# Modulation weights read one feed-forward block earlier, their partition sums placed inside low-rank attention

**Profiler page.** One profiled execution on the slowest core, in us unless ns is written; L12 is line 12 of the kernel. 1 busy time (PEld: TensorE's weight loads), 2 busy tenths in 40 slices (PEclk: granted clock), 3 DMA queues, 4 the chain that ended last, 5 costly groups with the idle time before them and its releaser, 6 DMA issues. The chain is left out here.

```text
span 2891.5 us, 32776 instructions
## 1 busy us (share of the span) xinstructions
PE 2702.1 (93%) x12786; PEld 2192.7 (76%) x12786; DVE 1628.2 (56%) x2323; ACT 729.7 (25%) x1339; POOL 794.1 (27%) x808
## 2 busy tenths in 40 slices
PE   6999999999999999999999899899999988759994
PEld 5888887777778888888888689788888777646663
DVE  4334468888744333565455556555455455556766
ACT  2101125555511101111011245321011144322323
POOL 1111121111112112121111278521112225234543
PEclk9999999999999999999999999999999899979997
DMA  4434432222123333344354400044354352149995
GB/s 134 146 102 140 135 90 73 66 66 70 55 82 96 97 99 95 95 133 144 109 150 119 137 1 1 16 131 144 109 148 124 52 77 41 30 160 329 383 396 229
DMA packets 465356, 347.22 MB, mean 120 GB/s; under 512 B 31970, under 2 KB 413747, under 8 KB 464947
## 3 DMA queue, kind: packets, MB, share of 16 engines
q1 hardware_dynamic: 429208, 270.12, 32.3%
q10 hardware_dynamic: 33690, 66.62, 6.6%
q0 software_dynamic: 2304, 8.39, 0.8%
HBM read 314.67 MB, written 30.41 MB: 119 GB/s over the span
## 5 line engine op out<-in xcount | busy, mean ns | idle before, releaser
L225 POOL TENSOR_SCALAR w_hi<-w_lo_exact 128x1024 fp32r<-128x1024 f32 x369 | 407.4, 1104 | 1751.4 <-DMA w_lo_exact<-in_ffn_w_gate 408.1
L240 PE MATMUL bank<-h_hi,w_hi 128*128 128x512 f32 x1992 | 790.1, 397 | 23.9 <-DVE h_lo L352 6.0
L242 PE MATMUL bank<-h_hi,w_lo 128*128 128x512 f32 x1992 | 778.2, 391 | 0.0
L241 PE MATMUL bank<-h_lo,w_hi 128*128 128x512 f32 x1992 | 778.1, 391 | 0.0
L232 DVE TENSOR_TENSOR w_lo<-w_lo_exact,w_hi 128x1024 fp32r<-128x1024 f32 x369 | 456.7, 1239 | 142.7 <-POOL w_hi L225 141.7
L240 PEld LDWEIGHTS bank<-h_hi,w_hi 128*128 128x128 f32 x1992 | 376.0, 189 | 112.6 <-issue 18.4
L241 PEld LDWEIGHTS bank<-h_lo,w_hi 128*128 128x128 f32 x1992 | 376.1, 189 | 79.0 <-issue 3.1
L242 PEld LDWEIGHTS bank<-h_hi,w_lo 128*128 128x128 f32 x1992 | 375.6, 189 | 79.2
L240 PE MATMUL bank<-g_hi,w_hi 128*128 128x512 f32 x704 | 278.4, 396 | 0.0
L241 PE MATMUL bank<-g_lo,w_hi 128*128 128x512 f32 x704 | 278.4, 396 | 0.0
L242 PE MATMUL bank<-g_hi,w_lo 128*128 128x512 f32 x704 | 278.4, 396 | 0.0
(11 more groups left out here) (467 smaller groups left out, 3685.3 us busy)
## 6 DMA issues: line engine op xcount, KB each, us to landing
w_lo_exact<-in_ffn_w_gate SPq DMA_DIRECT2D x88, 512.0 KB, 3.8
w_lo_exact<-in_ffn_w_up SPq DMA_DIRECT2D x88, 512.0 KB, 3.9
w_lo_exact<-in_ssm_w_in SPq DMA_DIRECT2D x48, 512.0 KB, 3.9
mod_w<-in_w_mod ACTq DMA_DIRECT2D x48, 512.0 KB, 3.8
e_lo_exact<-in_w_gate SPq DMA_DIRECT2D x92, 256.0 KB, 6.5
e_lo_exact<-in_w_up SPq DMA_DIRECT2D x92, 256.0 KB, 7.7
e_lo_exact<-in_w_down SPq DMA_DIRECT2D x46, 512.0 KB, 7.8
w_lo_exact<-in_ffn_w_down SPq DMA_DIRECT2D x32, 512.0 KB, 3.9
```

What stands on the lines that cost most here:

```text
L225: ge.tensor_scalar(k.w_hi[:, u % SLOTS, :], k.raw[:, u % SLOTS, :], 1.0, 0.0, ALU.mult, ALU.add).then_inc(*k.up("w hi", u))
L240: te.matmul(k.bank[bank][:, :], hi, x_hi, start=first, stop=False)
L241: te.matmul(k.bank[bank][:, :], hi, x_lo, start=False, stop=False)
L242: return te.matmul(k.bank[bank][:, :], lo, x_hi, start=False, stop=stop)
```

**Old kernel.**

- median of three runs: 2884.32 us
- profiled execution, time / span: 2892.76 us / 2891.5 us
- TensorE (PE) busy: 2702.1 us, 93%
- VectorE (DVE) busy: 1628.2 us, 56%
- ScalarE (ACT) / GpSimd (POOL) busy: 729.7 / 794.1 us
- mean granted clock of TensorE: 0.971
- chain that ended last: PE 31%, DVE 5%, DMA 2%, ACT 2%, POOL 2%

**Computes.**

```python
def second_block(x, c, w_mod, b_mod, ...):
    c_act = jax.nn.silu(c)
    mod = c_act @ w_mod[l] + b_mod[l]          # (1, 1024) @ (1024, 6144)
    shift_m, scale_m, gate_m, shift_f, scale_f, gate_f = jnp.split(mod, 6, axis=-1)
    h = modulate(rms_norm_2(x, norm_mix[l]), shift_m, scale_m)
    x = x + gate_m[:, None, :] * hybrid_mixer(h, ...)
    ...
```

**Change tried.** The loads and additions move from ffn10 and ffn11 to ffn01 and ffn10. The 48 sums are divided into six groups (4, 10, 7, 7, 10, 10), placed in low-rank attention's TensorE queue; the first 28 go to bank 7 and are taken before the first head's output writes that bank, the last 20 go to bank 0 after the last projection has left it. Bias and gains are added at the end of attention, ahead of its output projection.

```diff
+MOD_EARLY = 28
+
-def mod_end_tensor(k):
+def mod_sum_tensor(k, first, last):
     te = k.te
     te.wait_ge(*k.at("mod added", ((6, 7), HALF_FF)))
-    for n in range(48):
-        ins = te.matmul(k.bank[6][:, n:n + 1], k.mod_acc[:, span(n)], k.ones[:, 0:1], start=True, stop=True)
-    ins.then_inc(*k.up("mod summed", "all"))
+    for n in range(first, last):
+        ins = te.matmul(k.bank[7 if n < MOD_EARLY else 0][:, n:n + 1], k.mod_acc[:, span(n)], k.ones[:, 0:1], start=True, stop=True)
+    ins.then_inc(*k.up("mod summed", last))
+
+def mod_take_vector(k, first, last):
+    ve = k.ve
+    ve.wait_ge(*k.at("mod summed", last))
+    ve.tensor_tensor(k.mod[:, first:last], k.bank[7 if first < MOD_EARLY else 0][:, first:last], k.col("b_mod", first, last - first), ALU.add).then_inc(*k.up("mod", ("sum", last)))
 
 def mod_end_vector(k):
     ve = k.ve
-    ve.wait_ge(*k.at("mod summed", "all"))
-    ve.tensor_tensor(k.mod[:, 0:48], k.bank[6][:, 0:48], k.col("b_mod", 0, 48), ALU.add).then_inc(*k.up("mod", "sum"))
     ve.wait_ge(*k.last("mod"))
...
@@ mla_tensor
+    mod_sum_tensor(k, 0, 4)
     mla_squares_tensor(k, "kv_a", 0)
     mla_squares_tensor(k, "kv_a", 1)
...
     mla_project_tensor(k, 0, "kv")
+    mod_sum_tensor(k, 4, 14)
     mla_project_tensor(k, 1, "q")
     mla_project_tensor(k, 1, "kv")
     mla_turn_tensor(k, 0)
     for h in range(MLA_HEADS + 1):
+        if h < 2:
+            mod_sum_tensor(k, 14 + 7 * h, 21 + 7 * h)
         if h < MLA_HEADS:
...
         if h + 2 < MLA_HEADS:
             mla_project_tensor(k, h + 2, "q")
             mla_project_tensor(k, h + 2, "kv")
+        elif h < MLA_HEADS:
+            at = MOD_EARLY + 10 * (h + 2 - MLA_HEADS)
+            te.wait_ge(*k.at("normal", (MLA_HEADS - 1, "kv")))
+            mod_sum_tensor(k, at, at + 10)
@@ mla_output_tensor
     if h >= 2:
         te.wait_ge(*k.at("o lo", h // 2 - 1))
+    else:
+        te.wait_ge(*k.at("mod", ("sum", MOD_EARLY)))
@@ mla_vector
     for h in range(MLA_HEADS + 1):
+        if h == 1:
+            mod_take_vector(k, 0, MOD_EARLY)
         if h < MLA_HEADS:
             k.attention.scores_vector(h, h % 2, SCORE_BANKS, QK ** -0.5)
...
+    mod_take_vector(k, MOD_EARLY, 48)
+    mod_end_vector(k)
     projection_vector(k, "mla", k.unit_at["mla"] + LQ + LK + 1, lambda m: 1.0)
@@ build
-            tiles = {"ffn10": ((0, 1), (2, 3)), "ffn11": ((4, 5), (6, 7))}.get(stage)
+            tiles = {"ffn01": ((0, 1), (2, 3)), "ffn10": ((4, 5), (6, 7))}.get(stage)
             ffn_tiles(k, tiles is not None)
-            if stage == "ffn10":
+            if stage == "ffn01":
                 mod_begin_vector(k)
...
-            if stage == "ffn11":
-                mod_end_tensor(k)
-                mod_end_vector(k)
```

**Effect.** Run time stayed within half a per cent, down by 0.36%.

The changed kernel takes 2876.65 us, the median of 20 runs (2870.65 to 2884.25); the kernel before, run beside it 20 times, takes 2888.54 us (2881.05 to 2894.18). The ratio is 0.9964, 95% interval 0.9955 to 0.9972: faster by 0.36%, or 10.4 us by the ratio; the two medians lie 11.9 us apart. (The 2884.32 us ahead of the prediction was the median of the first three of those runs.)

What follows compares the result with a forecast made beforehand. Between the last feed-forward block and the mixer, TensorE alone was taken to set the time. From 2884.3 us, minus 15.6 at the mixer's start, plus 1 for sums in attention, 0 for feed-forward blocks: 2869.7 us, range 2865.5 to 2874.

Steps and rivals of the forecast that it cites:

- the whole start of the mixer moves up by those 15.6 us: Between last feed-forward block and mixer: without the sums, the norm's ones-matmul follows the residual at once, saving 15.6 us.
- GpSimd's preparation and the loads: At the mixer's start: they run beside the norm's chain and end well before their users, so the chain stays unchanged.
- The sums in attention: In low-rank attention's TensorE waits: at 0.24 us a sum all fit, at 0.39 us they overrun by 3.8 us; taken +1 us.
- The feed-forward blocks: VectorE's additions (36 us a block), a 5 us clear and the loads change blocks; taken as 0 for both blocks.

**Why the prediction was right in direction and wrong in size.**

**The main cause.** The kernel became faster because 48 one-column matmuls (15.5 to 18.6 us in one piece) no longer stand between the last feed-forward block and the mixer's norm. From the inverse root of ffn11's norm to that of the mixer's, the kernel took 369.0 to 372.1 us in three profiles with the sums there, and 355.8 to 356.4 us in five without: 14.5 us less in the mean. With only the loads and additions moved and the sums left in their old place, that stretch took 370.2 us, so the earlier loads did not bring it; that kernel was 3.2 us (0.3 to 5.8) faster than the one before, so of the total they may have brought a part.

**The forecast** was 2869.7 us, 14.6 us faster, with a range of 2865.5 to 2874; measured were 2876.65 us and a gain of 10.4 us by the ratio (8.1 to 13.0), 11.9 us between the medians. The miss of 7.0 us has two parts. The forecast stood on three runs of the kernel before, whose median was 2884.32 us; over 20 runs it is 2888.54, so 4.2 us are the base. The other 2.7 us are a gain taken too high (14.6 against 11.9 us).

**The step that failed** was "the whole start of the mixer moves up by those 15.6 us" with the chain behind it unchanged, because GpSimd's preparation and the loads "run beside it". The seam itself gave 14.5 us. The 15.6 us, VectorE's idle time, were one profile's: in two others with the sums at the seam it was 12.55 and 13.67 us, as the 48 sums took 15.5 and 16.6 us there instead of 18.6. And then the norm met GpSimd. Before, GpSimd wrote its zero fills for the mixer while VectorE stood idle waiting for the sums; with the sums gone, the fills and the norm start together. VectorE's first two scaled tiles took 4.80 us instead of 1.42, TensorE's wait before its first mixer matmul went from 3.9 to 7.4 us, and the mixer, norm to norm, from 259.9-260.9 to 262.1-262.9 us. Seam and mixer together became 12.4 us shorter in the mean, where 15.6 us were forecast. When the large fills were moved to where GpSimd waits for weight loads anyway, the two tiles took 1.63 us, the wait 4.1 us and the mixer 258.7 us, which shows the cause. Fills put right behind the norm only traded the wait for one of 4.3 us for weight parts. The Trainium skill (SBUF — State Buffer, "SBUF: two separate sides") says that a VectorE instruction with two SBUF inputs and a GpSimd instruction that reads SBUF exclude each other for a whole instruction. The trace agrees: the second tile, which reads x and the inverse root, took 3.2 us and ended 0.5 us after the 3.19 us fill beside it, which reads a tile of ones. The prediction looked at whether GpSimd would finish in time, and not at whom it would hold up.

**The sums in attention** were put at +1 us, by passes of 0.12 us in waits of 2.1 to 2.9 us. The fit was right: in groups of seven and ten sums a pass took 0.115 us, and rests of 0.6 us and more remained. The size was off, on the good side: attention came out at 291.5 to 293.9 us in four profiles with the sums inside, against 295.2 to 296.9 in three with them outside. With the sums left out altogether attention took 294.4 us and the kernel as long as with them (0.9957 and 0.9958 of before), so no cost of the sums shows there. That attention became shorter was not foreseen, and in the sum it hides what the mixer lost: that is luck. Why it did is not settled. From the inverse root of its norm to the scores of the fourth head it took 85.7 to 85.9 us with the sums outside, 81.8 to 83.1 us with them inside, and 83.5 us in the one profile with them left out. So most of the gain lies in those first heads, and some 2 us of it came with no sums in the queue at all. The granted clock over the first 20 us or so of these heads was 0.74 to 0.76 in the three profiles with the sums outside and 0.91 to 1.00 with them inside; with them left out it was 1.00, but 0.57 in the 8 us just before.

**The feed-forward blocks** were put at 0, and that held: the stretches with ffn01 and ffn10 took 363.4 to 363.6 us whether or not 36 us of additions and a clear of 5.2 us stood in them.

**What stays open.** The stages up to the experts give 14.5 (the seam) + 3.8 (attention) - 2.0 (the mixer), some 16 us in the mean of the profiles, more than the 10.4 us measured and more than the 14.6 forecast. So the failed step, which the stage lengths show, does not by itself account for the total; what took the rest is open, and the profiled runs lie up to 6 us off their kernel's median. The experts took 340.4, 341.9 and 340.4 us with the old seam, and 347.6, 339.5, 345.3, 337.9 and 344.7 us with the new. The long ones are those in which TensorE stayed at its lower level through the second 10 us of that stage, though it was busy without a gap (10.00 of 10.00 us), which happened in three of five profiles with the new seam and none of three with the old; the very same kernel showed both. Among the 20 runs of the changed kernel the nine with a mean clock of 0.972 or more average 2873.5 us, the eleven at 0.971 or less 2879.5. Whether the change makes the slow start likelier or it is chance, eight profiles do not tell.

**What to carry to other kernels.**

When a block of work that everything waits for is taken out, list what other engines did in its shadow: it now meets the critical chain, and an engine that ends in time can still hold up its neighbour. Here zero fills lengthened the next wait from 3.9 to 7.4 us, and moving them into their own engine's load gaps gave the stage back. For a forecast in absolute time, a base of three runs can be off by as much as the gain is misjudged (4.2 us here, where 20 runs spread over 13 us); state the gain apart from the base.

**What was not expected of the hardware.**

One 128x512 scaled tile on VectorE took 3.2 us beside a GpSimd fill of 3.19 us and 0.75 us without one. The same kernel's last stage took 339.5 us or 347.6 us, with the granted clock at 1.00 or 0.50 in one 10 us stretch at its start. Over the old block of 48 one-column sums the granted clock was 0.61 in its first 8.4 us and 0.50 after, though TensorE was busy throughout and the clock had been 1.00 in the 39 us of matmuls ahead of it. In two other profiles with this block it was 0.82 and 0.75 in the first 8.4 us and 0.50 after, and the block took 15.5 and 16.6 us instead of 18.6.
